# A decoder layer with a state-space scan and an index search: the threshold's steps of two search tiles move from GpSimd to ScalarE, and the scan's stored states move among its products

## The edit

In the index stage a signed tile's count is followed on ScalarE by the two instructions that compare its sum and step the threshold; GpSimd's steps are gone. The last batch of each set is split in four parts, one ahead of each of the first four rectifications. VectorE narrows the signed tiles' keys after bit 19 instead of bit 20. In the scan the stored states are transposed after the first four pairs' products and put in place between VectorE's first and second round; the sample step comes ahead of the third round; the final states' transposes come in the middle of the last round of products.

```diff
@@ scan, VectorE
-            dve.wait_ge(h0_ps, 1)
-            for i in range(2):
-                last = nc.vector.tensor_copy(hx[:, i, :, 1 + CH:], psum[:, i, 0:P].rearrange(
-                    "p (b m) -> p m b", b=NB))
-            last.then_inc(h0_put, 1)
...
             for q in range(M // QM):
                 ms = slice(q * QM, (q + 1) * QM)
+                if q == 1:
+                    sample_states()
+                if q == 2:
+                    sample_step()
...
@@ scan, TensorE
-            pe.wait_ge(h0_land, 32)
-            for i in range(2):
-                mm = pe.transpose(psum[:, i, 0:P], h0[:, i], cst["ident"][:])
-            mm.then_inc(h0_ps, 1)
...
+                if m == QM - 1:
+                    pe.wait_ge(h0_land, 32)
+                    for i in range(2):
+                        mm = pe.transpose(psum[:, i, 0:P], h0[:, i], cst["ident"][:])
+                    mm.then_inc(h0_ps, 1)
...
                 for j in range(4):
+                    if q == ROUNDS - 1 and j == 2:
+                        last_states()
...
@@ index, GpSimd
             for b in range(NB):
-                for i, at in sign_order[b * per_batch:(b + 1) * per_batch]:
-                    sign_step(nc, pool, signed[i], at)
@@ index, ScalarE
-            def signs(batch):
-                for i, b in sign_order[batch * per_batch:(batch + 1) * per_batch]:
+            def signs(batch, first=0, end=per_batch):
+                for i, b in sign_order[batch * per_batch + first:batch * per_batch + end]:
                     _, _, at, wide, _ = signed_tile(x, i)
-                    sign_count(nc, act, signed[i], x["find"]["lo" if b >= 16 else "hi"][:, at:at + wide],
+                    sign_count_step(nc, act, signed[i], x["find"]["lo" if b >= 16 else "hi"][:, at:at + wide],
                                x["find"]["eh" if i == SIGNED[0] else "sel"][:, KEYS - wide:], b)
...
                     for q in range(2):
                         read_keys(TURN * s + l, q)
-                    signs(TURN * s + l)
+                    if l < TURN - 1:
+                        signs(TURN * s + l)
                 for k, c in enumerate(order):
+                    if k < 4:
+                        signs(TURN * s + TURN - 1, k * per_batch // 4, (k + 1) * per_batch // 4)
                     n, w = 5 * s + k, 512 if c < 4 else NT
                     act.wait_ge(sd_ps, n + 1)
@@ index, VectorE
-                if at == 20:
+                if at == 19:
                     for i in SIGNED:
                         find_s[i].narrow()
@@ helper
+def sign_count_step(nc, act, g, src, junk, b):
+
+    here, there = g["nb"][:, b % 2:b % 2 + 1], g["nb"][:, 1 - b % 2:2 - b % 2]
+    half = 0.5 * float(1 << (15 - b % 16))
+    if b % 16 == 0:
+        act.wait_ge(g["keys_ready"], 1 + b // 16)
+    nc.scalar.activation(junk, src, ACT.Sign, bias=here, accum_out=g["sum"][:]).then_inc(g["counted"], 1)
+    act.wait_ge(g["counted"], b + 1)
+    nc.scalar.activation(g["over"][:], g["sum"][:], ACT.Sign, bias=g["less"][:]).then_inc(g["compared"], 1)
+    act.wait_ge(g["compared"], b + 1)
+    nc.scalar.activation(there, g["over"][:], ACT.Identity, bias=here, scale=-half).then_inc(g["stepped"], 1)
```

More of the change, by code:

```diff
@@ L971, in ssm_scan_phase @@
         h0_land, h0_ps, h0_put, g_ps, g_read = (sem(n) for n in ("h0_land", "h0_ps", "h0_put", "g_ps", "g_read"))
-        states_made, y_ps, y_act = (sem(n) for n in ("states_made", "y_ps", "y_act"))
+        states_made, hf_made, y_ps, y_act = (sem(n) for n in ("states_made", "hf_made", "y_ps", "y_act"))
         ys_ps, ys_read, fin_ps, fin_read, fin_out = (sem(n) for n in ("ys_ps", "ys_read", "fin_ps", "fin_read",
@@ L1009, in _, with sample_states, sample_step @@
             seq(nc.vector.memset(decay[:, :, 0:1], 0.0))
-            dve.wait_ge(h0_ps, 1)
-            for i in range(2):
-                last = nc.vector.tensor_copy(hx[:, i, :, 1 + CH:], psum[:, i, 0:P].rearrange(
-                    "p (b m) -> p m b", b=NB))
-            last.then_inc(h0_put, 1)
-            rot = s["rot"]
+            rot = s["rot"]
+            b0 = [hx[:, i, :, 1 + CH:].rearrange("p m b -> p b m") for i in range(2)]
+            a8 = [s["a8"][:, i].unsqueeze(1).broadcast_to([P, NB, M]) for i in range(2)]
+            gs = [g_sb[:, i, :, CH:].rearrange("p m b -> p b m") for i in range(2)]
+            tmp = hf_t[:, 0].rearrange("p (b m) -> p b m", b=NB)
+            def sample_states():
+                dve.wait_ge(h0_ps, 1)
+                for i in range(2):
+                    last = nc.vector.tensor_copy(hx[:, i, :, 1 + CH:], psum[:, i, 0:P].rearrange(
+                        "p (b m) -> p m b", b=NB))
+                last.then_inc(h0_put, 1)
+            def sample_step():
+                dve.wait_ge(h0_put, 1)
+                dve.wait_ge(g_read, 2 * M)
+                tt(hf[:, 0], b0[0], a8[0], ALU.mult)
+                tt(tmp, b0[1], a8[1], ALU.mult)
+                tt(hf[:, 0], hf[:, 0], tmp, ALU.subtract)
+                tt(hf[:, 0], hf[:, 0], gs[0], ALU.add)
+                tt(hf[:, 1], b0[0], a8[1], ALU.mult)
+                tt(tmp, b0[1], a8[0], ALU.mult)
+                tt(hf[:, 1], hf[:, 1], tmp, ALU.add)
+                nc.vector.tensor_tensor(hf[:, 1], hf[:, 1], gs[1], ALU.add).then_inc(hf_made, 1)
             for q in range(M // QM):
                 ms = slice(q * QM, (q + 1) * QM)
+                if q == 1:
+                    sample_states()
+                if q == 2:
+                    sample_step()
                 dve.wait_ge(g_read, 2 * (q + 1) * QM)
@@ L1042, in _ @@
                 nc.vector.tensor_tensor(hi, hi, si[:], ALU.add).then_inc(states_made, 1)
[L1044 to L1058, removed]
             dve.wait_ge(fin_ps, 1)
@@ L1115, in inputs, with last_states @@
                 return hx[half, i, g // 2, 0:CH] if prompt else hx[half, i, g // 2, 1 + CH:]
+            def last_states():
+                pe.wait_ge(hf_made, 1)
+                pe.wait_ge(ys_read, 8)
+                for i in range(2):
+                    pe.transpose(psum[0:M, 0, i * P:(i + 1) * P], hx[:, i, :, CH], cst["ident"][:])
+                    mm = pe.transpose(psum[:, 1, i * P:(i + 1) * P], hf[:, i].rearrange("p b m -> p (b m)"),
+                                      cst["ident"][:])
+                mm.then_inc(fin_ps, 1)
             terms = ("toep", "re", "im")
@@ L1140, in _ @@
                 mm.then_inc(y_ps, 2)
[L1141 to L1147, removed]
 def score_off(i):
@@ L1648, in opened @@
         nc.vector.memset(k["least"][0:rows], 2.0 * TOPK - 1.0 - n)
+        nc.vector.memset(k["less"][0:rows], 0.5 - (2.0 * TOPK - 1.0 - n))
         nc.vector.memset(k["nb"][0:rows, 0:1], 0.5 - 32768.0).then_inc(self.keys_ready, 1)
@@ L1672, in narrowed @@
         seq(nc.vector.tensor_scalar(k["least"][0:rows], want, 2.0, -1.0 - n, ALU.mult, ALU.add))
+        seq(nc.vector.tensor_scalar(k["less"][0:rows], want, -2.0, 1.5 + n, ALU.mult, ALU.add))
         nc.vector.memset(k["nb"][0:rows, 0:1], 0.5 - 32768.0).then_inc(self.keys_ready, 1)
@@ L1688, in sign_buffers @@
     g = {n: ctx.enter_context(nc.sbuf_tensor(f"{name}_{n}", [rows, w], F32)) for n, w in (
-        ("nb", 2), ("least", 1), ("sum", 1), ("over", 1), ("cnt", 1), ("want", 1), ("ge", 1), ("thr", 1), ("tlo", 1))}
+        ("nb", 2), ("least", 1), ("sum", 1), ("over", 1), ("cnt", 1), ("want", 1), ("ge", 1), ("thr", 1), ("tlo", 1), ("less", 1))}
     return g | {n: new_sem(nc, name + "_" + n) for n in ("keys_ready", "counted", "compared", "stepped")}
```

## The computation

```python
def _index_scores(qi, wi, ki):
    dots = jnp.einsum('bthd,bsd->bths', qi, ki).astype(jnp.float32) * IDX_DIM ** -0.5
    return jnp.einsum('bths,bth->bts', jax.nn.relu(dots), wi.astype(jnp.float32)) * N_IDX_HEADS ** -0.5

# the 256 best scored keys of every query are attended to
sc = _index_scores(qib, wib, ki)
sc = jnp.where((key_pos[None, :] <= tpos[:, None])[None], sc, -jnp.inf)
_, idx = lax.top_k(sc, n_sel)

# the state-space group: a complex scan over time, started from stored states h0 for the samples
_, _, hr, hi = lax.associative_scan(_ssm_combine, (a_r, a_i, bu_r, bu_i), axis=1)
hr = hr + pr * s_r - pi_ * s_i
hi = hi + pr * s_i + pi_ * s_r
y = einsum(hr, c_re) - einsum(hi, c_im) + d_skip * u        # and hr[:, -1], hi[:, -1] are outputs
```

## Baseline

| Stretch (us of the span) | what it is | PE busy | DVE busy | ACT busy | POOL busy | granted clock of PE |
|---|---|---|---|---|---|---|
| 340 to 370 | scan, first part | 24.50 | 23.92 | 15.80 | 0.00 | 0.94 |
| 370 to 394 | scan, second part | 18.60 | 23.01 | 2.91 | 0.00 | 0.52 |
| 394 to 410 | scan's end | 11.54 | 3.80 | 1.45 | 1.30 | 0.50 |
| 463 to 521 | index, set 0 | 24.16 | 56.13 | 40.08 | 25.17 | 0.53 |
| 521 to 580 | index, set 1 | 19.28 | 50.27 | 36.96 | 26.19 | 0.53 |

### Profiler output for the unedited kernel

How to read it: one execution, slowest core, us unless ns; L and a number is a source line. 1 busy time by engine, 2 the same in 40 slices (tenths; PEclk the granted TensorE clock), 3 DMA queues, 4 the chain that set the end, 5 groups by cost and what they waited for, 6 DMA issues and landing times. The chain is left out here.

```text
span 2144.0 us, 29192 instructions
## 1 busy us (share of the span) xinstructions
PE 1817.1 (85%) x8561; PEld 864.0 (40%) x8562; DVE 973.6 (45%) x1978; ACT 566.7 (26%) x1145; POOL 649.8 (30%) x1008
## 2 busy tenths in 40 slices
PE   5999978663486779778998979999999999998975
PEld 3755656421154346434444443333323333332322
DVE  4400048699799664236556642222222322222217
ACT  3000024247587843242211101111111111111105
POOL 0040000234311201001440025665655655555510
PEclk8999988585599699888999999999999999999987
DMA  7534020101020026454240369979899989999785
GB/s 283 146 137 139 2 65 6 35 10 40 1 79 1 1 115 279 160 187 166 109 153 30 116 261 345 362 244 360 245 325 377 314 302 308 359 357 340 247 288 225
DMA packets 107725, 402.98 MB, mean 188 GB/s; under 512 B 38409, under 2 KB 46397, under 8 KB 76286
## 3 DMA queue, kind: packets, MB, share of 16 engines
q1 hardware_dynamic: 77334, 298.98, 37.3%
q0 software_dynamic: 26704, 91.31, 15.0%
q10 hardware_dynamic: 3608, 11.68, 1.5%
HBM read 356.46 MB, written 63.95 MB: 196 GB/s over the span
## 5 line engine op out<-in xcount | busy, mean ns | idle before, releaser
L3534 PE MATMUL psum<-wx,hT_x 128*64 128x512 f32 x2208 | 516.2, 611 | 33.2 <-DMA wx<-in_w_e 27.3
L3534 PEld LDWEIGHTS psum<-wx,hT_x 128*64 128x64 f32 x2208 | 155.8, 140 | 331.2 <-issue 319.5
L3568 PE MATMUL psum<-wx,hidT_x 128*64 128x512 f32 x1104 | 248.7, 592 | 1.0 <-ACT hidT_x L3456 1.0
L2817 POOL DMA_INDIRECT hg<-scr_h,gather_idx x184 | 187.4, 1018 | 69.3 <-issue 67.4
L3488 DVE STREAM_TRANSPOSE hT_x<-hg 128x1024 f32<-128x1024 f32 x46 | 93.9, 2041 | 162.8 <-DMA hg<-scr_h,gather_idx 156.2
L3568 PEld LDWEIGHTS psum<-wx,hidT_x 128*64 128x64 f32 x1104 | 79.5, 137 | 158.0 <-issue 156.8
L3505 DVE TENSOR_SCALAR y_x<-psum,slot_gate 128x512 f32<-128x512 f32 x69 | 51.8, 751 | 175.1 <-PE psum L3568 140.3
L3441 POOL DMA_INDIRECT scr_acc<-y_x,add_idx x69 | 112.8, 1635 | 39.4 <-issue 39.4
L552 PE MATMUL psum<-hT,w 128*128 128x352 f32 (+1 forms) x384 | 121.5, 473 | 0.0
L2700 PE MATMUL psum<-wx 128*128 128x512 f32 x256 | 112.8, 600 | 1.6 <-PEq L2317 1.6
L3481 DVE TENSOR_TENSOR hid_x<-sa_x,psum 128x256 f32<-128x256 f32 x69 | 28.5, 413 | 180.7 <-ACT sa_x L3452 180.7
(11 more groups left out here) (726 smaller groups left out, 2921.5 us busy)
## 6 DMA issues: line engine op xcount, KB each, us to landing
wx<-in_w_e SPq DMA_DIRECT2D x201, 1024.0 KB
w_late<-in_w_ada SPq DMA_DIRECT2D x16, 1024.0 KB, 4.7
wa<-in_w_ada SPq DMA_DIRECT2D x8, 1024.0 KB, 7.9
xt<-in_x_prompt SPq DMA_DIRECT2D x16, 512.0 KB, 5.2
wx<-scr_acc SPq DMA_DIRECT2D x16, 512.0 KB, 8.3
scr_acc<-zero ACTq DMA_DIRECT2D x11, 512.0 KB, 5.4
wx<-in_w_out SPq DMA_DIRECT2D x2, 2048.0 KB, 12.1
scr_x<-x SPq DMA_DIRECT2D x8, 512.0 KB, 2.6
```

The lines of the kernel that those rows point to most:

```text
L2817: pool.indirect_dma_start(out=dst[:, u * QLEN:(u + 1) * QLEN], out_offset=None, in_=scr["h2"].rearrange("r (q c) -> (r q) c", q=QUARTERS), ...
L3534: mm = pe.matmul(psum[at, 2 + par, :].rearrange("p (j f) -> p j f", j=2), hT[:, par, k, at], w13[:, :, k], start=(k == 0), stop=(k == KD - 1))
L3568: mm = pe.matmul(psum[at, 5 + c, :], hidT[:, k, at], w2[:, k, c * 512:(c + 1) * 512], start=(k == 0), stop=(k == 1))
```

## Measured

The kernel now needs 1.4% more time.

The changed kernel takes 2177.34 us (median of 4 runs, 2171.34 to 2179.87); the kernel before takes 2143.11 us (median of 4). The ratio is 1.0136, with a 95% interval of 1.0108 to 1.0164: slower by 1.4%. Of 2143.11 us that is 29 us (23 to 35); the two medians lie 34 us apart, inside that interval. The profiled execution took 2171.34 us, the fastest of the four, and its span is 2169.1 us against 2144.0 before.

What follows compares the result with a forecast made beforehand. The prediction took ScalarE to set the end of the index stage. About 32 us there and 2 us in the scan made 34 us, or 22 with cheaper small instructions; it expected 30, giving 2172 us, range 2156 to 2181.

Steps and rivals of the forecast that it cites:

- ScalarE, not GpSimd, bounds the search of the two signed tiles: Index stage: ScalarE sets the end; over 64 counts it waited only 1.9 us for GpSimd, so moving steps removes almost no wait.
- The cost of a count's steps, about 0.64 us: Index stage, ScalarE: readout no longer overlapped plus two dependent one-column instructions add about 0.64 us a count, 5.1 us per batch of eight.
- What the split of the batches gives back: Index stage: set 0's last batch fills rectification waits of 3.4 and 3.1 us; next keys about 12 us later instead of 20.
- The earlier narrowing has the slack: Index stage, VectorE: narrowing one bit earlier makes VectorE wait, but it has the slack; no time was added for it.
- The scan about 2 us later: Scan: first products 2.6 us earlier, but copies (1.0 us), sample step (3.1 us) and four transposes (0.9 us) come in; about 2 us later.
- The total: Whole kernel: terms sum to 34 us more, 30 us expected, 2172 us predicted; chance of slower 0.91.
- That allowance: Index stage, ScalarE: small instructions of 0.2 us instead of 0.29 would make the 34 us sum 22, so 30 was expected.

## Looking back

### Why the prediction was right, and where a step of it was not

The main cause of the measured 1.4% is that the threshold's two steps per count moved onto ScalarE, the engine that sets the end of the index stage. With the steps put back on GpSimd and everything else left as changed, the kernel took 0.9981 of the time before (0.9971 to 0.9991) and the index stage 169.0 us instead of 201.7 us. With the steps alone moved to ScalarE in the kernel before, it took 1.0146 (1.0124 to 1.0167) and the stage 206.8 us instead of 170.6 us.

**ScalarE, not GpSimd, bounds the search of the two signed tiles: right.** ScalarE counts the two tiles in turn, so GpSimd's compare and step for one tile ran under the other tile's count, and 64 counts waited 1.9 us in all. There was almost nothing to remove. ScalarE was not the busiest engine: from 463 to 521 us it was busy for 40.08 us and VectorE for 56.13 us. But VectorE then stood 6.05 us waiting for the first signed tile's last threshold, so the end of the stage hung on ScalarE's chain of counts.

**The cost of a count's steps, about 0.64 us: right.** It is the 0.10 us by which the next count used to overlap the readout, plus two dependent instructions of one column at 0.29 us and two gaps of 0.03 us, less the 0.09 us by which the next count starts before the second of them ends. The profile after shows 295 and 294 ns for the two, and a pair of counts every 3.26 us instead of 1.96, which is 0.65 us a count. The durations came from instructions of the same kind in the last stage of the old profile, one column with an operand per partition. The Trainium skill, page "ScalarE: Activation LUTs", section "What ACT_TABLE_LOAD costs", gives about 280 ns plus 0.833 ns a column for an activation whose bias is such an operand, and 93 ns by which activations back to back overlap. The trace is near both, with 294 and 295 ns for one column and 0.09 us of overlap between the second small instruction and the next count.

**What the split of the batches gives back: right.** The last batch of the first set spreads over rectifications which had waited 3.4 and 3.1 us for TensorE, so the next set's keys were to come about 12 us later, and the stage to be about 32 us longer. The first copy of the next set's keys started at 527.44 us instead of 518.26, in a stage that began 3.0 us earlier: 12.2 us later. The whole stage was 31.1 us longer. With the steps alone on ScalarE, without the split, it was 36.2 us longer. With the steps on GpSimd the split shortened the counts by 5.4 us but the stage by only 1.5 us, since VectorE's search then ended last.

**The earlier narrowing has the slack: right.** VectorE waited 22.27 us at the narrowing, where the signed tiles' search goes over to the low half of the keys; with it eight bits later the wait was 2.61 us and the stage 202.2 us instead of 201.7 us.

**The scan about 2 us later: this step failed in its terms.** The prediction added VectorE's two copies of the stored states at 1.0 us, its sample step at 3.1 us and four transposes at 0.9 us, and took off 2.6 us of earlier start. The first round began 3.4 us earlier. The two copies took 0.4 us on VectorE's path; the old profile has 0.49 us for both together, and the 1.0 us is twice that. The sample step took 3.05 us, so the last states were ready at the same moment (394.01 against 393.94 us). The four transposes were no addition, since before they stood behind the last products and the end of the scan waited for them; after the change the final states were copied out by 400.5 us, ahead of the last products. A term for TensorE was missing: it stood idle for 5.66 us ahead of the samples' products, and these took 12.1 us at a granted clock of 0.50 instead of 7.1 us at 1.00. With the scan's part of the change alone the kernel took 1.0006 of the time before (0.9987 to 1.0025), -2.8 to +5.4 us, which neither shows a loss of 2 us nor excludes it. The changed scan was 62.1 to 66.2 us long in four profiles, with the granted clock of TensorE, and the old one 64.4 and 65.2 us; this spread is more than any term of the sum.

**The total: right, with some luck in its closeness.** The sum was 34 us, and the forecast 30 us after allowing for cheaper small instructions (0.2 us instead of 0.29). That allowance was not needed. The measured ratio gives 29 us (23 to 35) and the difference of medians 34 us, which does not decide between the two. What the profile confirms is the part of the index stage, 31.1 us against 32; the scan's 2 us, whose terms failed, were too small to show in the total.

### What to carry to other kernels

A hand-off between engines that the profile shows as hidden under other work costs nothing, and taking it back onto the engine that sets the end costs most of its length: here two instructions on a single column, each doing almost no arithmetic, took 0.65 us a count, and putting them back on GpSimd took 33 us out of the stage. Before shortening a chain, look up which wait ends last in the stage; the engine waited for need not be the busiest one. Then price the moved instructions by rows of the same kind, with their per-partition operands and the readout they wait for. A long wait on an engine that later waits again is not yet a cost: moving it made the second wait longer by the same amount.

### What the runs showed of the hardware that I had not expected

With the same schedule of the scan, the granted clock of TensorE from 370 to 394 us was 0.71 in the changed kernel, 0.72 with the scan's part alone and 0.50 in the two others, the changed kernel with the steps back on GpSimd and the one with the late narrowing. From VectorE's first instruction of the scan to its first of the index stage passed 62.1 and 62.6 us in the first two, and 65.2 and 66.2 us in the others. Here are 45 us of TensorE from the start of the samples' products in these two, first with the steps back on GpSimd, then with the late narrowing (stretch, us long, PE busy, granted clock, DMA share, GB/s):

```profile
356.70:401.70 45.00, 44.95 (x364) 0.50 0.03 4
```

```profile
364.40:409.40 45.00, 45.00 (x364) 0.50 0.03 4
```

TensorE was busy for all but 0.05 us of it and the clock still stayed at 0.50. In the other two it rose to full after 25 us and 22 us of the same products. A difference of 3 us in one profiled execution of this stage says nothing of the change.
